# Attention in a hybrid decoder layer: probabilities scaled before they are turned, values as the stationary operand

**Profile.** The page is one execution under the profiler, slowest core; times in us unless marked ns, Lnnn a source line. Parts: engine busy times, 40 slices in busy tenths (PEclk is TensorE's granted clock), DMA queues, the critical chain, the costliest instruction groups (busy, mean ns, idle before and its releaser), DMA issues.

```text
span 1581.6 us, 20708 instructions
## 1 busy us (share of the span) xinstructions
PE 1523.4 (96%) x7131; PEld 1068.0 (68%) x7131; DVE 1269.5 (80%) x1066; ACT 1002.0 (63%) x918; POOL 189.1 (12%) x132
## 2 busy tenths in 40 slices
PE   5999899997999999999999999999999999999997
PEld 3887655654666667666666676666666676666666
DVE  4323244458999999999999999999999999999973
ACT  5323323425677777777777777777777777777642
POOL 4000000004211111111111111111111111112000
PEclk9999799888999999999999999999999999999999
DMA  4134500244999999999999999999999999999921
GB/s 166 53 107 169 191 14 14 67 154 156 364 368 376 379 380 382 381 381 376 372 372 372 384 375 385 381 374 380 370 368 380 383 381 378 382 378 374 373 109 53
DMA packets 127393, 466.59 MB, mean 295 GB/s; under 512 B 8979, under 2 KB 9542, under 8 KB 127366
## 3 DMA queue, kind: packets, MB, share of 16 engines
q1 hardware_dynamic: 119510, 438.80, 73.3%
q0 software_dynamic: 7280, 25.33, 6.5%
q10 hardware_dynamic: 576, 2.10, 0.3%
HBM read 446.67 MB, written 19.53 MB: 295 GB/s over the span
## 4 chain that ended last, share of the span: by engine, by line
PE 92%; DVE 4%; issue 2%; ACT 1%; DMA 1%; POOL 0%; SPq 0%; POOLq 0%; ACTq 0%; DVEq 0%
PE ps L1183 44%; PE ps L1215 22%; PE ps L987 9%; PE ps L1003 4%; PE ps L1302 2%; PE ps L1065 1%; PE ps L1171 1%; PE ps L1222 1%; PE ps L1198 1%; PE ps L1055 1%; PE ps L941 1%; PE ps L1027 1%; PE ps L1088 1%; PE ps L1086 0%; PE ps L1078 0%
## 5 line engine op out<-in xcount | busy, mean ns | idle before, releaser
L1480 DVE TENSOR_TENSOR HL<-W,HL 128x2048 fp32r<-128x2048 f32 x384 | 869.6, 2284 | 55.1 <-ACT HL L771 51.2
L771 ACT ACTIVATE HL<-W 128x2048 fp32r<-128x2048 f32 x382 | 731.8, 1917 | 183.8 <-PE ps L1183 107.9
L1183 PE MATMUL ps<-HL,XTh 128*96 128x512 f32 x2048 | 565.9, 398 | 3.6 <-DVE HL L1480 3.6
L1183 PEld LDWEIGHTS ps<-HL,XTh 128*96 128x96 f32 x2048 | 324.8, 162 | 136.6 <-DVE HL L1480 4.4
L1183 PE MATMUL ps<-HL,XTl 128*96 128x512 f32 x1024 | 320.7, 395 | 0.0
L1215 PE MATMUL ps<-HL,HIDTh 128*96 128x512 f32 x1024 | 280.9, 396 | 1.7 <-DVE HIDTl L1508 1.3
L1215 PEld LDWEIGHTS ps<-HL,HIDTh 128*96 128x96 f32 x1024 | 162.7, 161 | 81.8 <-issue 13.6
L1183 PEld LDWEIGHTS ps<-HL,XTl 128*96 128x96 f32 x1024 | 165.9, 162 | 70.9
L599 POOL DMA_INDIRECT y_sums<-actT,row_of x31 | 57.1, 1842 | 951.0 <-ACT actT L825 951.0
L1215 PE MATMUL ps<-HL,HIDTl 128*96 128x512 f32 x512 | 159.6, 393 | 0.0
L1215 PEld LDWEIGHTS ps<-HL,HIDTl 128*96 128x96 f32 x512 | 82.7, 161 | 35.3
(11 more groups left out here) (271 smaller groups left out, 1385.6 us busy)
## 6 DMA issues: line engine op xcount, KB each, us to landing
W<-in_w_dram SPq DMA_DIRECT2D x384, 1024.0 KB, 8.2
wst<-in_w_in_dram SPq DMA_DIRECT2D x6, 2048.0 KB, 8.0
H<-in_x_dram SPq DMA_DIRECT2D x8, 512.0 KB, 6.3
wst<-in_w_out_dram SPq DMA_DIRECT2D x2, 2048.0 KB, 10.7
W<-in_w_ple_gate_dram SPq DMA_DIRECT2D x4, 1024.0 KB, 7.8
y_sums<-M SPq DMA_DIRECT2D x1, 2688.0 KB, 15.6
f_rows<-M ACTq DMA_DIRECT2D x4, 512.0 KB, 2.7
out_dram<-TL SPq DMA_DIRECT2D x4, 512.0 KB, 2.6
```

Source lines behind the costliest of these rows:

```text
L771: act.activation(HL[:, k % HRING, 0], w_slot(k), ACT.Copy).then_inc(w_hi, 1)
L1183: last = pe.matmul(ps[0:CAP, 2 * h + n], xt[:, c], HL[:, s, part, cc * 1024 + n * 512:cc * 1024 + (n + 1) * 512], start=(h == 0 and c == 0 ...
L1480: dve.tensor_tensor(HL[:, k % HRING, 1], w_slot(k if ready is None else k - 4), HL[:, k % HRING, 0].bitcast(F32), ALU.subtract).then_inc(w ...
```

**Old kernel.**

| | before |
|---|---|
| median of 3 runs | 1580.39 us |
| profiled execution | 1583.35 us |
| its span | 1581.6 us |
| PE, DVE, ACT busy in the span | 1523.4, 1269.5, 1002.0 us |
| mean granted TensorE clock | 0.976 |
| tile t=3, 268.40 to 313.80 us: PE, DVE, ACT busy | 42.41, 19.16, 15.42 us |
| granted clock in that tile | 0.89 |

**Task.**

```python
probs = jax.nn.softmax(jnp.concatenate(scores, axis=-1), axis=-1)
probs = probs.reshape(B, H, MOBA_Q_BLOCK, n_sel + 1, MOBA_BLOCK)
out = jnp.einsum('bhqk,bhkd->bhqd', probs[:, :, :, n_sel], vo)
for j in range(n_sel):
    vj = vb[b_idx, h_idx, sel[..., j]].astype(f32)
    out = out + jnp.einsum('bhqk,bhqkd->bhqd', probs[:, :, :, j], vj)
...
h = h + jnp.concatenate([o_moba, o_gla], axis=-1) @ w_out[i]
```

**Change tried.** Each head's probabilities are multiplied by the reciprocal of their row sum on VectorE, in place, before TensorE turns them. In the value product, the values are the stationary operand (128 keys x 64 columns) and the turned probabilities the moving one (128 keys x 128 queries); the two heads of a pair write partitions 0 to 63 and 64 to 127, alternating at each block of keys. The result is already turned, so ScalarE copies it to actT. The turning of the output tile is left out, and the turning of the gated half and of one half of the residual is placed ahead of the last pair's value product.

```diff
--- before.py
+++ after.py
@@ -272,13 +272,12 @@
         pt_done = sem("pt_done")
         pt_out = sem("pt_out")
         pv_done = sem("pv_done")
-        om_out = sem("om_out")
+        p_scaled = sem("p_scaled")
         go_done = sem("go_done")
         go_sq = sem("go_sq")
         go_ss = sem("go_ss")
         go_rs = sem("go_rs")
         on_ready = sem("on_ready")
-        tm_done = sem("tm_done")
         tm_out = sem("tm_out")
         tg_done = sem("tg_done")
         tg_out = sem("tg_out")
@@ -372,6 +371,7 @@
         NGRP = 37
         BB_PARTS = 1
         Y_BANK = [6, 0, 2, 0]
+        TURN_BANK = [2, 1]
         slope = [2.0 ** (-8.0 * (h + 1) / MH) for h in range(MH)]
         dbase = [0, 128, 384, 768]
 
@@ -755,8 +755,8 @@
                 act.wait_ge(tg_done, t + 1)
                 act.activation(actT[:, 4:8, t * P:(t + 1) * P], ps[:, 2].rearrange("p (c q) -> p c q", c=4), ACT.Copy,
                                scale=vc[:, 18:19]).then_inc(tg_out, 1)
-                act.wait_ge(tm_done, t + 1)
-                act.activation(actT[:, 0:4, t * P:(t + 1) * P], ps[:, 2].rearrange("p (c q) -> p c q", c=4), ACT.Copy).then_inc(tm_out, 1)
+                act.wait_ge(pv_done, (t + 1) * MH)
+                act.activation(actT[:, 0:4, t * P:(t + 1) * P], ps[:, 0].rearrange("p (c q) -> p c q", c=4), ACT.Copy).then_inc(tm_out, 1)
                 if t >= 1:
                     store_f(t - 1)
             def split_hi(b, k, tail_k=None):
@@ -1008,17 +1008,12 @@
 
                 pe.wait_ge(h_ready, 2 * t + i + 1)
                 if i == 0:
-                    pe.wait_ge(om_out, min(t + 2, NT))
+                    pe.wait_ge(tg_out, min(t + 2, NT))
                 else:
                     pe.wait_ge(on_ready, min(t + 2, NT))
                 for c in range(4):
-                    last = pe.transpose(ps[:, i, c * P:(c + 1) * P], H[:, t, (4 * i + c) * P:(4 * i + c + 1) * P], ident[:])
+                    last = pe.transpose(ps[:, TURN_BANK[i], c * P:(c + 1) * P], H[:, t, (4 * i + c) * P:(4 * i + c + 1) * P], ident[:])
                 last.then_inc(ft_done, 1)
-
-            def ffn_in(t):
-
-                for i in (1, 0):
-                    turn_h(t, i)
 
             def router(t):
                 pe.wait_ge(ft_out, 2 * t + 2)
@@ -1056,22 +1051,25 @@
                                       start=True, stop=True).then_inc(s_done, 1)
                     if j >= 2:
 
-                        for h in (2 * j - 4, 2 * j - 3):
-                            u = t * MH + h
-                            pe.wait_ge(pt_out, u + 1)
-                            if t >= 1 and h == 0:
-                                pe.wait_ge(om_out, t)
-                            for k in range(t + 1):
-                                last = pe.matmul(ps[:, 0, h * 64:(h + 1) * 64], PTs[:, u % 2, k * P:(k + 1) * P], v_[:, k, h * 64:(h + 1) * 64],
-                                                 start=(k == 0), stop=(k == t))
-                            last.then_inc(pv_done, 1)
+
+                        p0 = j - 2
+                        pe.wait_ge(pt_out, t * MH + 2 * p0 + 2)
+                        if t >= 1 and p0 == 0:
+                            pe.wait_ge(tm_out, t)
+                        for k in range(t + 1):
+                            for i in range(2):
+                                h = 2 * p0 + i
+                                last = pe.matmul(ps[64 * i:64 * i + 64, 0, p0 * P:(p0 + 1) * P], v_[:, k, h * 64:(h + 1) * 64],
+                                                 PTs[:, h % 2, k * P:(k + 1) * P], start=(k == 0), stop=(k == t))
+                                if k == t:
+                                    last.then_inc(pv_done, 1)
                     if t >= 1:
                         for c in MIX_STEPS[j]:
                             mix_out(t - 1, c // NC, c % NC)
                     if 1 <= j <= MH // 2:
 
                         for u in (t * MH + 2 * j - 2, t * MH + 2 * j - 1):
-                            pe.wait_ge(p_exp, u + 1)
+                            pe.wait_ge(p_scaled, u + 1)
                             if u >= 2:
                                 pe.wait_ge(pt_out, u - 1)
                             for k in range(t + 1):
@@ -1088,21 +1086,18 @@
                             last = pe.matmul(ps[:, 1, h * P:(h + 1) * P], AT[:, h * P:(h + 1) * P], vg[:, t, h * P:(h + 1) * P],
                                              start=False, stop=True)
                         last.then_inc(go_done, 1)
-
-                pe.wait_ge(on_ready, t + 1)
+                    if j == MH // 2:
+                        pe.wait_ge(on_ready, t + 1)
+                        if t >= 1:
+                            pe.wait_ge(tg_out, t)
+                        for c in range(4):
+                            last = pe.transpose(ps[:, 2, c * P:(c + 1) * P], ON[:, c * P:(c + 1) * P], ident[:])
+                        last.then_inc(tg_done, 1)
+                        if t >= 1:
+                            turn_h(t - 1, 1)
+
                 if t >= 1:
-                    pe.wait_ge(tm_out, t)
-                for c in range(4):
-                    last = pe.transpose(ps[:, 2, c * P:(c + 1) * P], ON[:, c * P:(c + 1) * P], ident[:])
-                last.then_inc(tg_done, 1)
-                if t >= 1:
-                    ffn_in(t - 1)
-                pe.wait_ge(om_out, t + 1)
-                pe.wait_ge(tg_out, t + 1)
-                for c in range(4):
-                    last = pe.transpose(ps[:, 2, c * P:(c + 1) * P], OMS[:, c * P:(c + 1) * P], ident[:])
-                last.then_inc(tm_done, 1)
-                if t >= 1:
+                    turn_h(t - 1, 0)
                     router(t - 1)
             A = NT * TOPK
             A3 = A - TOPK
@@ -1411,7 +1406,7 @@
 
             def half_turned(t, i, count):
                 dve.wait_ge(ft_done, count)
-                dve.tensor_copy(actT[:, 4 * i:4 * i + 4, t * P:(t + 1) * P], ps[:, i].rearrange("p (c q) -> p c q", c=4)).then_inc(ft_out, 1)
+                dve.tensor_copy(actT[:, 4 * i:4 * i + 4, t * P:(t + 1) * P], ps[:, TURN_BANK[i]].rearrange("p (c q) -> p c q", c=4)).then_inc(ft_out, 1)
 
             def logits(t):
                 dve.wait_ge(lg_done, t + 1)
@@ -1425,6 +1420,14 @@
                 for i in (1, 0):
                     half_turned(t, i, 2 * t + 2 - i)
                 logits(t)
+
+            def scale_pair(u):
+
+                n = (u // MH + 1) * P
+                dve.wait_ge(p_exp, u + 2)
+                link(dve.reciprocal(rinv[:, u:u + 2], rsum[:, u:u + 2]))
+                for i in (u, u + 1):
+                    dve.tensor_scalar(Pm[:, i % 4, 0:n], Pm[:, i % 4, 0:n], rinv[:, i:i + 1], None, ALU.mult).then_inc(p_scaled, 1)
 
             dve.wait_ge(consts, 17)
             for t in range(NT):
@@ -1442,6 +1445,8 @@
                                              in1=ps[:, 4 + h % 2, 0:n], op0=ALU.mult, op1=ALU.add).then_inc(s_masked, 1)
                     dve.wait_ge(s_masked, u + 1)
                     dve.tensor_reduce(nmax[:, u:u + 1], Pm[:, u % 4, 0:n], AX.X, ALU.max, negate=True).then_inc(m_ready, 1)
+                    if h % 2 == 1 and h >= 3:
+                        scale_pair(u - 3)
                     if t >= 1 and h == 3:
                         add_mix(t - 1, 0)
                     if h == 4:
@@ -1457,19 +1462,10 @@
                         dve.tensor_tensor(ON, ON, rg[:, t], ALU.mult).then_inc(on_ready, 1)
                     if t >= 1 and h == 6:
                         add_mix(t - 1, 1)
+                scale_pair(t * MH + MH - 2)
                 if t >= 1:
                     ffn_mean(t - 1)
-
-                dve.wait_ge(p_exp, (t + 1) * MH)
-                link(dve.reciprocal(rinv[:, t * MH:(t + 1) * MH], rsum[:, t * MH:(t + 1) * MH]))
-                if t >= 1:
                     ffn_rows(t - 1)
-                dve.wait_ge(pv_done, (t + 1) * MH)
-                if t >= 1:
-                    dve.wait_ge(tm_done, t)
-                dve.tensor_tensor(OMS.rearrange("p (h v) -> p h v", h=MH), ps[:, 0].rearrange("p (h v) -> p h v", h=MH),
-                                  rinv[:, t * MH:(t + 1) * MH].unsqueeze(2).to_broadcast([P, MH, HD]), ALU.mult).then_inc(om_out, 1)
-                if t >= 1:
                     ffn_turned(t - 1)
             def rest_x(b):
                 dve.wait_ge(xh_ready, b + 1)
```

**After the run.** Run time stayed within half a per cent, down by 0.31%.

The changed kernel took 1578.19 us (median of 17 runs, 1572.54 to 1583.15) beside 1582.83 us of the kernel before (17 runs, 1578.59 to 1586.32): ratio 0.9969, 95% interval 0.9957 to 0.9981. In a second comparison it was 1577.25 us (12 runs) beside 1583.92 us (17 runs), ratio 0.9961 (0.9944 to 0.9978). So it gains some 5 to 7 us.

A forecast was written before the change was run, and what follows sets the result against it. Attention was taken as a relay bound by TensorE's own order. Passes 10 us plus turns 4 us minus scaling 6 us gave 8 us gained, taken as 7.5: 1573 us, range 1566 to 1581.

The forecast's parts named there:

- the scaling: Reciprocals and multiplies on VectorE before TensorE's turning: 1 to 2 us a tile, about 6 us lost in all.
- The passes of the value product: Attention's value product: alternating column halves bring a pass to about 60 ns; 160 passes save about 10 us of TensorE.
- The turns left out and moved: Attention output's turns go, gated and residual turns fill the last pair's wait: about 1 us a tile, 4 us gained.
- the 10 + 4 us of the forecast: Gains in attention before the scaling's cost: 10 us from shorter value-product passes, 4 us from turns left out or moved.
- The picture of the last tile: Last row tile: TensorE nearly back to back, then idle for the third and fourth pairs' softmax and the last copy.
- the bad case: Column halves don't overlap, passes stay about 107 to 121 ns, lower clock lengthens scaling waits: about 1586 us; slower 0.09.
- The place in VectorE's order: Third pair's turning waits for the fourth pair's masks and maxima, then its own scaling; part of 1 to 2 us a tile.
- The expert stage: The stage after attention should start earlier by the same amount as attention gains; sum 8 us, taken as 7.5.

**Why the prediction was right or wrong.**

The forecast was a gain of 8 us, taken as 7.5, to 1573 us. The kernel became faster, by 4.6 us in the first comparison and 6.7 us in the second (ratios 0.9969 and 0.9961). The direction held and the range held the time; the size was too large. The mis-sized step is the scaling: forecast at 6 us, it took 8.5 us of the 13.5 us that the rest of the change is worth, and the forecast's sum had nothing in it for the lower clock.

**The passes of the value product, forecast to fall from 121 to about 60 ns, 10 us in all.** Right in size. (The value product multiplies the probabilities with the values; a pass is one of the two instructions of a float32 matmul.) They take 64 ns at the full clock (1.02 us for 16, where it was 1.93). With 160 passes that is 160 x 57 ns = 9.1 us of TensorE's order. The reason was half right: with the same passes ordered so that neighbours write the same column half, a pass takes 94 ns and the kernel only some 2 us more. Part of the shortening goes with the narrower stationary operand, the other part is the overlap. That every microsecond of it shortens the kernel was assumed and is not shown: the reordering made the passes 4.8 us longer in all, for these 2 us. The Trainium skill, TensorEngine Tiling (Array Packing), "When to Use Tiling", recommends this very exchange of operands with two column tiles where the moving operand has 64 columns or fewer; the trace agrees, 121 to 64 ns, a factor of 1.9.

**The turns left out and moved, forecast at 4 us.** Not refuted, and rather too small. With the gated half's turns and half of the residual's turns put back behind the last pair, the kernel took 1585.37 us, about 7 us more than the changed kernel, and TensorE waited 3.4 us longer in its trace. Most of the 7 us goes with the clock, by the account below: it withheld 40.6 us in the mean of 12 runs, against 35.2.

**The scaling, forecast to cost 6 us, 1 to 2 us a tile.** This is the step that was mis-sized. With the reciprocals and multiplies left out the kernel took 1569.24 us, ratio 0.9915. So what the change takes away was worth 13.5 us, near the 10 + 4 us of the forecast, and the scaling cost 8.5 us (0.9969 - 0.9915 of 1583 us) instead of 6. That is the main cause of the measured outcome: the gain is real, and about six tenths of it goes back with the scaling, into waiting for scaled probabilities and into a lower clock. That the scaling costs several microseconds is clear of the noise; its size is known only to about 5 to 12 us, so that the 6 us alone are not refuted.

The picture of the last tile that the forecast began from, TensorE idle for the third and the fourth pair of heads, holds for the third: TensorE waited 2.6 us there in the kernel before and then ran at half speed for most of 10 us, while the fourth pair's value product followed its turning without a gap.

Two things were missed in the term of the scaling. The multiply was priced too high, at 0.69 us a head where it takes 0.44. What follows the wait was priced only for the bad case: the forecast counted waits by their own length and named the lower clock only as a way to a slower kernel. The trace shows TensorE idle for 2.0 and 2.7 us before the turning of the third pair of heads in tiles 1 and 3 (a tile is 128 queries, counted from 0), and after that the turning and the value product run at half speed, the lower of the two clock levels (granted 0.50 from 222 to 226 us). With two products of no use (four passes) put into that same wait in each of the tiles 1 to 3, 5 us more of TensorE work in all, the kernel took 1574.22 us where the change took 1577.25 us on the same chip, with intervals that overlap: the scaled probabilities came as late as before, and tile 3 went from 42.62 us at a granted clock of 0.92 to 39.96 us at 1.00.

How much is clock can be told from all runs. Each run's span times (1 - its mean granted clock) is the part of it that the clock withheld. In the mean it is 35.2 us for the changed kernel (17 runs), 29.8 us without the scaling (6 runs) and, beside 35.5 us of the change on the same chip, 30.7 us with the wait filled (6 runs). The spans themselves are 1575.7, 1567.2 and, beside 1575.8, 1572.5 us. So 5.4 of the 8.5 us that the scaling costs go with the clock, and the filler wins back 4.8 of the clock and pays about 1.5 for itself. Within one kernel a microsecond so withheld went with 0.5 to 1.0 us of time, so this is an account, not an exact split.

The same account takes some of the credit from the 13.5 us. The kernel before, on the chip of the kernel without scaling, withheld 37.2 us in the mean of 24 runs, so 7.4 us of that gain go with the clock, for which the forecast had no term. That 13.5 comes so near to 10 + 4 is in part luck.

The remaining 3 us of the scaling are waiting. But the clock does not hang on the long wait for scaled probabilities alone. With each pair's scaling one head earlier on VectorE that wait fell from 12.2 to 3.0 us in total, all in tile 0, while the wait for ScalarE's copies rose from 2.2 to 9.3 us; in tiles 1 to 3 TensorE was then idle for 11.2 us, as without the scaling. The kernel took 1574.90 us, still 5.7 us more than without the scaling. Tile 0, where the chain is bare, took 21.09 us against 18.82, and in the other tiles the same instructions ran at a lower clock (0.89 against 1.00 in tile 3; in the mean of all runs 0.9779 against 0.9810). The place in VectorE's order that the forecast named was rightly seen, but it is not the whole cost, and what sets the clock there stays open.

**The expert stage, forecast to follow by the same amount.** Not shown either way. Behind attention the profiled execution of the kernel before took 1267.3 us and two of the changed kernel 1268.2 and 1262.7 us.

**What to carry to other kernels.**

Where a step moves from behind a matmul to ahead of it, its price is not its own duration but where the slower engine's order puts it, plus what TensorE's clock does behind the wait. Here steps behind waits of 2.0 and 2.7 us ran at half speed; a forecast should give that a price in its sum and not only in its bad case. Look for work of TensorE's own to move into such a wait: here even useless products came with a faster kernel (1574.22 against 1577.25 us, intervals overlapping). A product with 64 moving columns gained 1.9 times by making the 64-column operand stationary and alternating the column halves, and about half of the 57 ns saved came without any overlap.

**What the runs showed of the hardware that was not expected.**

The length of a wait alone does not decide the clock. Without the scaling TensorE waited 3.0 us for ScalarE's copies in tile 3, and that tile kept a granted clock of 1.00; with the scaling one head earlier it waited the same 3.0 us at the same step, and the tile ran at 0.89; in tile 1 of the changed kernel 2.0 us of waiting were followed by the lower level. What differs is not shown by these runs; the effect stands in the mean over many, 0.9810 without the scaling (6 runs) against 0.9776 in the changed kernel (17 runs).

Passes of a 64-column stationary operand that all write one column half took 94 ns with 128 moving columns, less than the 121 ns of a 128-column stationary operand with only 64 moving columns. The moving operand's width was not what set the old pass.
